# A two-layer encoder trunk: the weight-sum pieces of block 1 are moved by GpSimd's queue instead of SyncE's

### Which function is being tuned?

```python
D_MODEL, SEQ, CHUNK = 1024, 2048, 64
RET_HEADS, RET_QK_DIM, RET_V_DIM = 4, 256, 512

def retention_layer(h, w_in, w_out):
    proj = h @ w_in
    q, k, v, g = jnp.split(proj, [D_MODEL, 2 * D_MODEL, 2 * D_MODEL + RET_WIDTH], axis=-1)
    ...   # rotary q and k, chunkwise retention with a running state, per-head normalisation of o
    y = o * jax.nn.silu(g)
    return y @ w_out

def reference(x, ...):
    h = x
    h = h + retention_layer(rmsnorm(h, ret_norm[0]), ret_w_in[0], ret_w_out[0])
    kb, vb = shared_kv(h, kv_norm, w_kv)
    h = h + swa_sink_layer(rmsnorm(h, swa_norm[0]), swa_w_in[0], swa_sinks[0], swa_w_out[0], kb, vb)
    return rmsnorm(h, final_norm)
```

### What was edited?

The loads and stores of the pieces leave SyncE's program and stand in GpSimd's, behind the sums of the same piece: after a piece GpSimd waits for its lo part, issues the two stores, and then the two loads of the piece after the next. The first two pieces are loaded once block 0's weights have all been read. SyncE's program in a head of block 1 is now the chunk loads and the loads of stored sums; the load of one of these, T3, also stands one place later.

```diff
@@ -444,7 +444,7 @@
             def comb_rows(h, q):
                 return comb_w[(4 * h + q) * P:(4 * h + q + 1) * P, :, :]
 
-            def combining_head(b, h, last_store=None):
+            def combining_head(b, h):
                 at = Place("head", b, h)
 
                 def load_comb(dst, q):
@@ -452,65 +452,19 @@
                     sp.wait_ge(comb_stored.sem, at(comb_stored, 4))
                     sp.dma_start(dst.bitcast(F32), comb_rows(h, q)).then_inc(t_loaded[q].sem, 16)
 
-                def load_piece(h, j):
-
-                    if j >= 2:
-                        sp.wait_ge(comb_lo.sem, Place("head", b, h)(comb_lo, j - 1))
-                    elif h > 0:
-                        sp.wait_ge(comb_lo.sem, Place("head", b, h - 1)(comb_lo, PIECES - 1 + j))
-                    for i in range(2):
-                        if j < 2:
-                            n = h * HEAD_CHUNKS + 6 + i
-                            src = stream[n * P:(n + 1) * P, :].rearrange("p (a i n) -> p a i n", a=2, i=2)[:, :, j, :]
-                        else:
-                            n = h * HEAD_CHUNKS + 2 + 2 * i
-                            src = stream[n * P:(n + 2) * P, (j - 2) * 512:(j - 1) * 512].rearrange("(c p) n -> p c n", p=P)
-                        sp.dma_start(raw[j % 2][:, i * HALF:(i + 1) * HALF].rearrange("p (a n) -> p a n", a=2), src).then_inc(comb_raw[j % 2].sem, 16)
-
-                def store_piece(j):
-
-                    sp.wait_ge(comb_lo.sem, at(comb_lo, j + 1))
-                    for i in range(2):
-                        if j < 2:
-                            dst = comb_w[4 * h * P:4 * (h + 1) * P, i, j * 512:(j + 1) * 512]
-                        else:
-                            dst = vg_w[4 * h * P:4 * (h + 1) * P, i, (j - 2) * 512:(j - 1) * 512]
-                        sp.dma_start(dst.rearrange("(q p) n -> p q n", p=P),
-                                     stage[:, i, :].rearrange("p (q n) -> p q n", q=4)).then_inc(comb_stored.sem, 16)
-
-                if h == 0:
-                    load_piece(0, 0)
-                    load_piece(0, 1)
-                for c in range(3):
+                for c in range(6):
                     load_split(at, c, split_rows(h, c), CHUNK)
-                    if c == 1 and h > 0:
-                        last_store()
-                        load_piece(h, 1)
-                store_piece(0)
-                load_piece(h, 2)
-                load_split(at, 3, split_rows(h, 3), CHUNK)
-                store_piece(1)
-                load_piece(h, 3)
-                load_split(at, 4, split_rows(h, 4), CHUNK)
-                store_piece(2)
-                load_piece(h, 4)
-                load_split(at, 5, split_rows(h, 5), CHUNK)
-                store_piece(3)
-                load_piece(h, 5)
                 sp.wait_ge(o_mm.sem, at(o_mm, 4))
                 load_comb(t4hl, T4)
-                load_comb(t3hl, T3)
                 for c, q, first in ((6, T1, 0), (7, T2, HALF)):
                     sp.wait_ge(w_used.sem, at(w_used, c - 1))
                     load_comb(whl[c % 2][:, :, 0:HALF], q)
                     sp.dma_start(whl[c % 2][:, :, HALF:].bitcast(F32),
                                  split_rows(h, 6)[:, :, first:first + HALF]).then_inc(w_ready[c % 2].sem, 16)
+                    if c == 6:
+                        load_comb(t3hl, T3)
                 sp.wait_ge(yt_mm.sem, at(yt_mm, 4))
                 sp.dma_start(b22hl.bitcast(F32), split_rows(h, 7)[:, :, HALF:]).then_inc(b22_loaded.sem, 16)
-                store_piece(4)
-                if h < HEADS - 1:
-                    load_piece(h + 1, 0)
-                return lambda: store_piece(5)
 
             def fast_head(b, h):
                 at = Place("head", b, h)
@@ -537,7 +491,7 @@
                         sp.wait_ge(half_used.sem, at(half_used, j - 3))
                     sp.dma_start(slot[j % 4].bitcast(F32), src).then_inc(half_ready[j % 4].sem, 16)
 
-            def post_loads(b, last_store=None):
+            def post_loads(b):
                 at = Place("post", b)
                 used, ready = ring(b)
                 for c in range(POST_CHUNKS):
@@ -548,13 +502,10 @@
                         sp.wait_ge(used.sem, at(used, c - 1))
                     sp.dma_start(whl[c % 2][:, :, 0:width(n)].bitcast(F32),
                                  split_w[n * P:(n + 1) * P, :, 0:width(n)]).then_inc(ready[c % 2].sem, 16)
-                    if c == 1 and last_store is not None:
-                        last_store()
-
-            last_store = None
+
             for h in range(HEADS):
-                last_store = combining_head(1, h, last_store)
-            post_loads(1, last_store)
+                combining_head(1, h)
+            post_loads(1)
             sp.wait_ge(comb_stored.sem, Place("head", 1, HEADS - 1)(comb_stored, 2 * PIECES))
             for b in range(FAST, BLOCKS):
                 for h in range(HEADS):
@@ -622,6 +573,33 @@
                 if c == Q0:
                     h_root(Place("post", 0), 1)
             h_root(Place("post", 0), 2)
+            def load_piece(h, j):
+
+                for i in range(2):
+                    if j < 2:
+                        n = h * HEAD_CHUNKS + 6 + i
+                        src = stream[n * P:(n + 1) * P, :].rearrange("p (a i n) -> p a i n", a=2, i=2)[:, :, j, :]
+                    else:
+                        n = h * HEAD_CHUNKS + 2 + 2 * i
+                        src = stream[n * P:(n + 2) * P, (j - 2) * 512:(j - 1) * 512].rearrange("(c p) n -> p c n", p=P)
+                    pool.dma_start(raw[j % 2][:, i * HALF:(i + 1) * HALF].rearrange("p (a n) -> p a n", a=2), src).then_inc(comb_raw[j % 2].sem, 16)
+
+            def store_piece(at, j):
+
+                h = at.h
+                pool.wait_ge(comb_lo.sem, at(comb_lo, j + 1))
+                for i in range(2):
+                    if j < 2:
+                        dst = comb_w[4 * h * P:4 * (h + 1) * P, i, j * 512:(j + 1) * 512]
+                    else:
+                        dst = vg_w[4 * h * P:4 * (h + 1) * P, i, (j - 2) * 512:(j - 1) * 512]
+                    pool.dma_start(dst.rearrange("(q p) n -> p q n", p=P),
+                                   stage[:, i, :].rearrange("p (q n) -> p q n", q=4)).then_inc(comb_stored.sem, 16)
+                if j + 2 < PIECES:
+                    load_piece(h, j + 2)
+                elif h < HEADS - 1:
+                    load_piece(h + 1, j + 2 - PIECES)
+
             def comb_piece(at, j, own_lo=False):
 
                 pool.wait_ge(comb_raw[j % 2].sem, at(comb_raw[j % 2], 2 * (j // 2) + 2))
@@ -639,6 +617,7 @@
                 if own_lo:
                     pool.wait_ge(comb_hi.sem, at(comb_hi, j + 1))
                     pool.tensor_tensor(stage[:, 1, :].bitcast(F32R), raw[j % 2], stage[:, 0, :], ALU.subtract).then_inc(comb_lo.sem, 1)
+                store_piece(at, j)
 
             def x_sums_lo(b):
 
@@ -653,6 +632,10 @@
                     pool.wait_ge(a_hi.sem, at(a_hi, HI_ORDER.index(a) + 1))
                     pool.tensor_tensor(ahl[a][1], asum[a], ahl[a][0].bitcast(F32), ALU.subtract).then_inc(s_parts_lo.sem, 1)
 
+            for i in range(2):
+                pool.wait_ge(w_ready[i].sem, 16 * (BLOCK_CHUNKS // 2))
+            load_piece(0, 0)
+            load_piece(0, 1)
             for b in range(1, BLOCKS - 1):
                 for h in range(HEADS):
                     at = Place("head", b, h)
```

### Where does the old version spend its time?

How to read it: one execution, slowest core, us unless ns; L and a number is a source line. 1 busy time by engine, 2 the same in 40 slices (tenths; PEclk the granted TensorE clock), 3 DMA queues, 4 the chain that set the end, 5 groups by cost and what they waited for, 6 DMA issues and landing times.

```text
span 2484.2 us, 28654 instructions
## 1 busy us (share of the span) xinstructions
PE 2409.2 (97%) x11216; PEld 1974.8 (79%) x11216; DVE 1482.3 (60%) x2034; ACT 680.1 (27%) x1470; POOL 441.2 (18%) x326
## 2 busy tenths in 40 slices
PE   7999999999988999999999999999999999999998
PEld 6888888877767777778888888888888887888886
DVE  6555655577546566573758565655567746557374
ACT  2212312235121212122452221213252312213143
POOL 2111111221245465540001000001001100000000
PEclk9999999999999999999999999999999999999999
DMA  8667565646698898884268878776347987787433
GB/s 350 269 225 288 215 256 222 240 165 230 238 360 342 340 356 339 348 336 173 102 222 290 302 253 276 258 248 233 136 152 237 334 266 273 261 271 254 169 102 145
DMA packets 131833, 625.84 MB, mean 252 GB/s; under 512 B 8864, under 2 KB 9632, under 8 KB 109728
## 3 DMA queue, kind: packets, MB, share of 16 engines
q1 hardware_dynamic: 122864, 588.53, 65.1%
q10 hardware_dynamic: 8880, 36.18, 3.9%
HBM read 471.58 MB, written 153.09 MB: 251 GB/s over the span
## 4 chain that ended last, share of the span: by engine, by line
PE 79%; DVE 9%; DMA 5%; issue 2%; ACT 2%; SPq 1%; POOL 1%; DVEq 0%; ACTq 0%; POOLq 0%
PE ps L687 25%; PE ps L689 25%; PE ps L688 25%; DMA whl<-split_w 4%; PE ps L1197 2%; DVE ff L1957 1%; SPq L468 1%; DMA comb_w<-ff 1%; DVE ff L2250 1%; PE ps L1207 1%; DVE fr L1656 1%; DVE ff L2065 1%; ACT ff L1494 1%; PE ps L1005 1%; DVE mx L2290 1%
## 5 line engine op out<-in xcount | busy, mean ns | idle before, releaser
L687 PE MATMUL ps<-whl,xhi 128*128 128x512 f32 (+1 forms) x1088 | 418.4, 385 | 9.6 <-DMA whl<-split_w 6.7
L689 PE MATMUL ps<-whl,xlo 128*128 128x512 f32 (+1 forms) x1088 | 412.5, 379 | 0.0
L688 PE MATMUL ps<-whl,xhi 128*128 128x512 f32 (+1 forms) x1088 | 411.4, 378 | 0.0
L687 PE MATMUL ps<-xhi,whl 128*128 128x512 f32 x768 | 308.8, 402 | 35.7 <-DMA whl<-split_w 17.9
L689 PE MATMUL ps<-xhi,whl 128*128 128x512 f32 x768 | 303.5, 395 | 0.0
L688 PE MATMUL ps<-xlo,whl 128*128 128x512 f32 x768 | 303.2, 395 | 0.0
L687 PE MATMUL ps<-whl,fr 128*128 128x512 f32 x640 | 256.7, 401 | 2.4 <-DVE whl L1698 2.1
L689 PE MATMUL ps<-whl,fr 128*128 128x512 f32 x640 | 253.6, 396 | 0.0
L688 PE MATMUL ps<-whl,fr 128*128 128x512 f32 x640 | 253.5, 396 | 0.0
L687 PEld LDWEIGHTS ps<-whl,xhi 128*128 128x128 f32 x1088 | 205.7, 189 | 48.3 <-DMA whl<-split_w 7.3
L689 PEld LDWEIGHTS ps<-whl,xlo 128*128 128x128 f32 x1088 | 205.4, 189 | 39.0
(11 more groups left out here) (215 smaller groups left out, 3838.7 us busy)
## 6 DMA issues: line engine op xcount, KB each, us to landing
whl<-split_w SPq DMA_DIRECT2D x60, 2048.0 KB, 8.4
whl<-split_w SPq DMA_DIRECT2D x118, 1024.0 KB, 6.9
split_w<-whl SPq DMA_DIRECT2D x44, 2048.0 KB, 7.2
whl<-vg_w SPq DMA_DIRECT2D x64, 1024.0 KB, 6.8
raw<-in_stream SPq DMA_DIRECT2D x44, 1024.0 KB, 9.4
vg_w<-ff SPq DMA_DIRECT2D x32, 1024.0 KB, 7.7
whl<-comb_w SPq DMA_DIRECT2D x32, 1024.0 KB, 6.3
raw<-in_stream SPq DMA_DIRECT2D x50, 512.0 KB, 9.4
```

The costliest lines, as they stand in the source:

```text
L687: pe.matmul(dst, lhs[0], rhs[0], start=start, stop=False)
L688: pe.matmul(dst, lhs[0], rhs[1], start=False, stop=False)
L689: return pe.matmul(dst, lhs[1], rhs[0], start=False, stop=stop)
```

### How fast was the old version?

| | |
|---|---|
| time, median of 3 runs | 2481.46 us (2479.07 to 2483.15) |
| profiled execution | 2486.01 us, its span 2484.2 us |
| TensorE busy | 2409.2 us (97%) |
| VectorE, ScalarE busy | 1482.3 us (60%), 680.1 us (27%) |
| GpSimd busy | 441.2 us (18%) |
| granted TensorE clock | 0.99 of full speed |
| HBM traffic | 471.58 MB read, 153.09 MB written, 251 GB/s over the span |

### Faster or slower?

The edit cost 8.5% of the run time.

With the change the kernel takes 2692.68 us (median, 2691.39 to 2696.62) where the kernel before takes 2482.31 us beside it: ratio 1.0851, 95% interval 1.0832 to 1.0869. That is 210 us slower.

The account below looks back on a forecast made before the run. TensorE, busy 97% of the span, was taken to bound the kernel, so only its waits count in block 1. The terms -20 + 12 + 14 + 10 gave +16 us: 2497 us, range 2465 to 2530.

Parts of the forecast that it names:

- the price of the four issues: On GpSimd, a piece's two stores and two loads were estimated at SyncE's longest set, 5.7 us.
- each delay of the four sums: On GpSimd, the next piece's four sums come after the issues; two such delays for piece 2, some 3 us each.
- Gained at the chunk loads: At block 1's head boundaries, TensorE's waits for chunk loads total 24.6 us; 20 us counted as gained.
- Lost by the later lo parts of pieces 1 and 2: For piece 2, 6 us of delay against about 3 us of VectorE slack: 3 us a head, 12 in all.
- Lost by the later root: Piece 3's issues make the root 3.4 us late, with normalisation, gating and TensorE's transposes: 14 us.
- Lost by the later projection sums: After piece 4 the lo parts of the projection sums come 3 us late: 10 us for four heads.
- the sums' later start: On GpSimd, the next piece's four sums (6.30 us) come after the lo-part wait and issues, no longer beside lo part and store.
- The faster case: GpSimd issues a set in some 3.4 us; nearly only 4 us at the roots is lost, about 2465 us; chance of faster 0.32.

### Why was the prediction wrong?

The forecast was 2497 us (2465 to 2530), slower by 0.6%; the kernel became 8.5% slower, 2692.68 us.

**The main cause.** GpSimd's queue has room for only part of what it is told to issue, and GpSimd stands still until there is room. The launch gives it 1024 bytes (`dynamic_dma_scratch_size`). A piece's two stores and two loads are 100 entries on each transfer engine (SyncE's queue lost 38400 packets, 33 per store and 17 per load and engine). 51 entries went out at once; an issue that would have made 66 or more waited, and each of the 47 issues that waited began 0.31 to 0.34 us after an earlier transfer of that queue had landed. In the four heads that is 272 us of idle time ahead of second stores and second loads. With the space doubled to 2048 bytes and nothing else changed the kernel took 2497.58 us: 195 of the 210 us were that space. The Trainium skill describes rings in SBUF to which GpSimd writes its descriptors (DMA: Bandwidth & Descriptors, SWDGE vs HWDGE vs iDMA) and has 16 bytes for a descriptor (the same page, Terms); as an estimate that is 64 in 1024 bytes, and the runs agree, with 51 in flight at once and not 66. Whether the room counts entries, packets or bytes they don't show.

**The step that failed: the price of the four issues.** I wrote that no row shows what an issue costs on GpSimd, and priced the set of a piece, two stores and two loads, by SyncE's longest, 5.7 us. With that, and without a reason, it put at nothing the time for which an issue there may wait for room. The issues themselves cost less, 3.0 us for four. But in the first head the set took 11 to 20 us from first to last (671.15 to 682.32 us, 692.51 to 712.78 us, 748.83 to 768.65 us), since the second store waits until the first has landed and the second load until the second store has. As the queue's room was unknown, the upper bound should have been the landing of two stores: 2 x 7.7 us by the page before, some 15 us as an estimate. The sum also used 3 us, not 5.7, for each delay of the four sums and of the projection sums, and gave no working for it.

**The paths were right.** With the space doubled, each term of the sum can be held against its measurement in TensorE's waits. Gained at the chunk loads: 20 us forecast, 21.0 measured (24.6 to 3.6). Lost by the later lo parts of pieces 1 and 2, which VectorE has to make before v's: 12 forecast, 24.2 measured. Lost by the later root: 14 forecast, 8.1 measured. Lost by the later projection sums: 10 forecast, 3.6 measured. The three losses are off by factors of 1.7 to 2.8, one too low and two too high. That the time with the space doubled, 2497.58 us, is the forecast's 2497 us is luck: the errors cancel. In the changed kernel the same three waits appear, at 115.4, 68.8 and 42.7 us: the same chain, fed with sets some four to seven times as long.

**The order on GpSimd cost nothing by itself.** I counted the sums' later start as a loss, since they stand behind the lo part and the issues. With GpSimd waiting for the lo part and all transfers left on SyncE the kernel took 2479.30 us, 0.2% less than before. The hi part had waited for the store anyway (119 us in all), and the sums only moved into that wait (57 us left). So the wait for the lo part ahead of the sums, which the forecast counted too, cost nothing here.

**The loads could have been moved at little cost, the stores not.** With the loads alone on GpSimd, in 1024 bytes, the kernel took 2492.65 us (0.3% slower); with the stores alone 2648.44 us (6.6% slower). A pair of loads, 34 entries, went out back to back; of a pair of stores, 66, the second waited in all 24 sets.

**The other side.** The faster case that I named, a set of 3.4 us and 2465 us, came about in its first half only: with 2048 bytes a set took 3.0 us and the kernel still was 0.5% slower than before. The 24 us more that TensorE waits for v's lo parts eat the gain. How much of them is the 3 us of issues and how much is later landing of the transfers wasn't separated.

### What carries over to other kernels?

When a transfer is moved to another engine's queue, ask not only what an issue costs but how much that queue can hold: count the entries of what is issued in a row against the space that the launch reserves, and put nothing with a reader behind an issue that may have to wait for room. In a trace such a wait has no releaser: here it was an issue of normal length (0.7 to 0.8 us) with 4 to 15 us of idle time "issue" ahead of it. Idle time of that name alone proves little (the kernel before has 96 us of it on GpSimd, with no transfer issued there); what settles it is that the issue begins just after an earlier transfer of the same queue has landed. And an engine whose work others wait for in program order (here a 1 us root that releases the whole normalisation) is a poor place for issues that can block.

### What did the runs show of the hardware that was not expected?

An issue that waits for room on GpSimd's queue shows no releaser, but it begins 0.31 to 0.35 us after a landing on that queue: so in all 47 waits of the changed kernel, all 24 with the stores alone, the one over 1 us with the loads alone and both that are left with 2048 bytes.

In GpSimd's queue a transfer is about half as many packets as in SyncE's: 48 loads are 6912 packets on it and 13056 on SyncE's, 48 stores 13056 and 25344. So it isn't shown what fills the room. A room of 51 to 65 entries, counted by SyncE's packets, holds the issues that were held in 1024 bytes; so would one of 27 to 33 of GpSimd's own packets (three loads are 27, two stores 34), or one of at least 1.5 and less than 2 MB in flight. With 2048 bytes one store waited 4.2 us with a single store, 33 entries, in flight, where 23 other pairs went out back to back; none of these counts explains that.

TensorE's granted clock fell with the waits. Windows of the changed kernel (from and to, length, busy time of PE, PEld, DVE, ACT and POOL with the number of instructions, granted clock, share of the transfer engines, GB/s):

```profile
1030.00:1160.00 130.00, 71.06 (x294) 56.95 (x294) 42.82 (x46) 17.23 (x25) 60.85 (x48) 0.75 0.59 210
...
1330.00:1520.00 190.00, 188.43 (x918) 156.59 (x919) 101.92 (x225) 71.77 (x236) 3.37 (x3) 0.99 0.46 164
```

In the heads of block 1 it is 0.75 to 0.86 on average, a mix of its two levels of 1.2 and 2.4 GHz, where TensorE sits idle for up to 29 us at a time; behind them it is 0.99. The price is small here: 12.5 us more of busy time for the same matmuls.
